# Four modulation units of the second layer multiplied in the first layer's attention, not after its router

**Profiler page.** How to read it: one execution, slowest core, us unless ns; L and a number is a source line. 1 busy time by engine, 2 the same in 40 slices (tenths; PEclk the granted TensorE clock), 3 DMA queues, 4 the chain that set the end, 5 groups by cost and what they waited for, 6 DMA issues and landing times. The chain is left out here.

```text
span 2078.8 us, 22585 instructions
## 1 busy us (share of the span) xinstructions
PE 1733.4 (83%) x7512; PEld 917.4 (44%) x7512; DVE 592.6 (29%) x1405; ACT 539.7 (26%) x1227; POOL 364.3 (18%) x313
## 2 busy tenths in 40 slices
PE   5999899898887888788849999989778878888772
PEld 3456565554333333333325556554534343344430
DVE  1120678223111111111141127861311111112114
ACT  2101456521112111112131025663121121112112
POOL 2000862010111011111130029320110111111111
PEclk7999999997999999999979999999789999999996
DMA  9323443025999889999971333310359999999993
GB/s 339 136 86 117 162 140 99 1 113 208 381 401 404 357 330 387 398 407 390 384 238 61 116 128 132 134 55 21 111 212 367 391 405 408 398 412 382 396 412 134
DMA packets 91383, 527.56 MB, mean 254 GB/s; under 512 B 13840, under 2 KB 20080, under 8 KB 66736
## 3 DMA queue, kind: packets, MB, share of 16 engines
q1 hardware_dynamic: 72720, 489.43, 59.8%
q0 software_dynamic: 13040, 24.58, 3.8%
q10 hardware_dynamic: 5552, 12.65, 1.6%
HBM read 521.11 MB, written 23.86 MB: 262 GB/s over the span
## 5 line engine op out<-in xcount | busy, mean ns | idle before, releaser
L1062 PE MATMUL ps<-ring,arena 128*64 128x512 f32 x2928 | 706.5, 641 | 161.5 <-DMA ring<-in_w_exp_up 141.4
L1062 PEld LDWEIGHTS ps<-ring,arena 128*64 128x64 f32 x2928 | 278.3, 147 | 546.7 <-issue 523.7
L810 PE MATMUL ps<-ring,hT 128*128 128x512 f32 (+1 forms) x1024 | 366.0, 516 | 0.8 <-ACT hT L1260 0.8
L810 PEld LDWEIGHTS ps<-ring,hT 128*128 128x128 f32 x1024 | 193.4, 191 | 157.4 <-issue 147.1
L551 DVE TENSOR_TENSOR arena<-ps,arena 64x512 f32<-64x512 f32 (+1 forms) x64 | 44.3, 693 | 691.8 <-ACT arena L1345 472.3
L771 POOL DMA_INDIRECT yexp_d<-arena,masks x64 | 59.3, 927 | 930.0 <-DVE arena L559 930.0
L1345 ACT ACTIVATE arena<-ps 128x512 f32<-128x512 f32 x64 | 38.2, 597 | 618.6 <-PE ps L1062 590.1
L1337 ACT ACTIVATE arena<-ps,modc 128x128 f32<-128x128 f32 x256 | 96.2, 456 | 62.5 <-PE ps L1050 61.2
L810 PE MATMUL ps<-arena,probsT 128*128 128x64 f32 x768 | 104.0, 281 | 7.4 <-ACT probsT L1252 6.4
L810 PEld LDWEIGHTS ps<-arena,probsT 128*128 128x128 f32 x768 | 97.8, 200 | 14.9 <-ACT probsT L1252 10.7
L909 PE MATMUL ps<-arena,hT 128*128 128x512 f32 x192 | 101.3, 639 | 3.3 <-issue 3.3
(11 more groups left out here) (193 smaller groups left out, 1521.2 us busy)
## 6 DMA issues: line engine op xcount, KB each, us to landing
ring<-in_w_exp_gate SPq DMA_DIRECT2D x64, 2048.0 KB, 14.4
ring<-in_w_exp_up SPq DMA_DIRECT2D x64, 2048.0 KB, 18.9
ring<-in_w_exp_down SPq DMA_DIRECT2D x64, 2048.0 KB, 10.3
ring<-in_w_ada SPq DMA_DIRECT2D x24, 2048.0 KB, 8.7
ring<-in_w_in SPq DMA_DIRECT2D x8, 2048.0 KB, 21.2
ring<-in_w_out SPq DMA_DIRECT2D x4, 2048.0 KB, 7.9
ring<-in_w_in SPq DMA_DIRECT2D x6, 1024.0 KB, 5.7
xn_d<-arena ACTq DMA_DIRECT2D x8, 512.0 KB, 2.6
```

The source lines that it names most:

```text
L810: last = pe.matmul(out, lhs(k), rhs(k), start=(k == 0), stop=(k == n - 1))
L1062: last = [pe.matmul(outs[c][HALF * c:HALF * c + HALF, :], lhs(k)[:, 0:HALF], rhs(c, k), start=(k == 0), stop=(k == n - 1), tile_position=( ...
```

**Timings so far.**

| | before |
|---|---|
| median of 3 runs | 2079.45 us (2075.99 to 2081.71) |
| span of the profiled execution | 2078.8 us |
| TensorE busy | 1733.4 us (83%) |
| VectorE busy | 592.6 us (29%) |
| ScalarE busy | 539.7 us (26%) |
| GpSimd busy | 364.3 us (18%) |
| HBM read | 521.11 MB |
| mean DMA rate | 254 GB/s |
| TensorE waiting for expert weights (up projection) | 141.4 us |

**Reference program.**

```
ca = jax.nn.silu(c)
for l in range(DEPTH):
    mod = ca @ w_ada[l] + b_ada[l]
    sh1, sc1, gt1, sh2, sc2, gt2 = [m[:, None, :] for m in jnp.split(mod, 6, axis=-1)]
    h = rms_norm(x, g_norm1[l]) * (1.0 + sc1) + sh1
    proj = h @ w_in[l]
    ...
    mix = jnp.concatenate([ya, yb, yc, yd], axis=-1) @ w_out[l]
    x = x + gt1 * mix
    h2 = rms_norm(x, g_norm2[l]) * (1.0 + sc2) + sh2
    x = x + gt2 * hier_moe(h2, w_router_group[l], w_router_expert[l],
                           w_exp_gate[l], w_exp_up[l], w_exp_down[l])
return rms_norm(x, g_final)
```

**Patch.** The second layer's units 0 to 3 are appended to the first layer's list of units for the attention, which so has twelve; the list after the router is empty. In both layers a unit is now multiplied every third step. In the order of loads the four units stand ahead of the output projection's two.

```diff
-ADA_STEP = 4
+ADA_STEP = 3
...
-ADA_LATER = [[(l, u) for u in range(NORM1_UNITS, UNITS_ADA)] for l in range(DEPTH)]
-ADA_NEXT = [[(l + 1, u) for u in range(NORM1_UNITS) if l + 1 < DEPTH] for l in range(DEPTH)]
+ADA_LATER = [[(l, u) for u in range(NORM1_UNITS, UNITS_ADA)] + [(l + 1, u) for u in range(NORM1_UNITS) if l + 1 < DEPTH] for l in range(DEPTH)]
+ADA_NEXT = [[] for l in range(DEPTH)]
```

**Forecast.** TensorE was taken as short of time in the first layer's attention, busy 190.58 of 210 us. Sum: 2079.5 + 14.5 (four units there) - 3.4 (router stretch) = 2090.6 us; predicted 2090 us, range 2081 to 2096.

**After the run.** New time over old: 1.0071, so slower.

The changed kernel takes 2092.34 us (median of six runs, 2090.45 to 2096.4) against 2080.58 us for the kernel before beside it (six runs). The ratio is 1.0071, with a 95% interval of 1.0048 to 1.0095: slower by 14.8 us, between 10.0 and 19.8. The ratio goes by fast runs alone: one run of the kernel before, 2104.16 us, was in a slower state and is left out of it, so 14.8 us is more than the 11.8 us between the two medians.

The account below looks back on a forecast made before the run.

Parts of the forecast that it names:

- The direction and the time: Whole kernel: 2090 us, 2081 to 2096; slower by over 0.3% given chance 0.72, within 0.3% 0.20, faster 0.08.
- Four units add 16.0 us to TensorE, 1.5 us of it vanish in its waits: First layer's attention: four moved units at 4.00 us of TensorE work each, less 1.5 us hidden in waits, +14.5 us.
- The closer spacing in the second layer counts as nothing: Second layer's attention: its eight units stay, only closer together, counted as no time.
- The removal after the router brings 3.4 us, not the 19 us that the units occupy: First layer, last logits to first expert product: units sit mostly in TensorE's waits for VectorE's routing, so -3.4 us.
- The earlier weights bring nothing more: First layer's experts: first product waits 1.50 us for ScalarE, not for a load, so earlier weights gain nothing.
- a gain of 21.8 us from the head start: Expert stream at 384 GB/s: strongest way to faster, gaining the four 2 MB units' whole head start, giving 2072 us.

**Why the prediction was right in its time and wrong in three of its terms.**

The main cause of the slower time is the closer spacing of the units in the attention (one every third step instead of every fourth), more than the four units that were moved. With the spacing alone changed, and the four units left after the router, the kernel took 2093.06 us, 1.0061 of before (1.0035 to 1.0086): by its time as slow as the whole change, 2092.34 us, 1.0071 (1.0048 to 1.0095). With the four units moved, but the second layer at its old spacing and no more units than before in the first steps of the first layer's attention, it took 2084.45 us, 1.0030 (1.0011 to 1.0048); the stages of its one trace add up to about +12 us, so between 6 and 12 us are left without the closer spacing. With the whole change and only the second layer back at the old spacing it took 2089.32 us, 1.0060 (1.0034 to 1.0086), which can't be told from the whole change.

The attention runs through three groups of heads, 16 steps each. In the first group TensorE sets the pace: it was busy 51.17 of 55.70 us before, VectorE 38.91. In the second group VectorE sets it wherever a step has no unit: it was busy 17.55 us of five such steps of 18.58 us together, while TensorE, when behind, did such a step in 2.99 us. The closer spacing puts a fifth unit into the first group and takes one out of the second. The first group got about 6 us longer, and the second got no shorter. The four units, added to that spacing, cost another 9.4 us in the first layer's attention, and their removal from behind the router gave 4.9 us back.

- **The direction and the time: right, in part by luck.** Forecast 2090 us (2081 to 2096), slower; measured 2092.34 us, 1.0071 of before (1.0048 to 1.0095). The terms that gave the forecast were of other sizes, as follows.

- **"Four units add 16.0 us to TensorE, 1.5 us of it vanish in its waits": the 16.0 us of work were right, the +14.5 us for them were not.** TensorE's busy time in that attention is 171.49 us at the closer spacing without them and 187.26 us with them. The 19.4 us of idle time were read from a window that begins 23 us ahead of the attention, which alone had 18.2 us, so that does little. In the whole change the first layer's attention took 206.60 and 204.74 us in two traces, against 187.65, 187.13 and 188.72 us with eight units at the old spacing: +17.8 us. But with its eight units at the closer spacing and none added, it took 196.26 us already (one trace), +8.4. So the four units cost about 9.4 us there. Three of them fell into the second group, which grew from 72.01 to 77.68 us, 5.7 us for 12.0 us of work, and one into the third, which grew from 62.05 to 66.73. With four units added to a second group that already had four, the attention took 204.13 us, +16.3, and nothing vanished. How much of a unit vanishes goes by how many units its group already holds.

- **The bank that two users share: not in the prediction.** At the closer spacing two steps of the attention have both the turn of a finished pair of heads and a unit's product, which write the same accumulator bank, and the products waited 4.0 us together until ScalarE had copied the heads out. The Trainium skill, Perfetto Trace Analysis, section Matmuls, advises that independent matmul groups rotate through different accumulator banks so that copying out overlaps the next product. The waits in this trace are of the kind that this would avoid, 2.18 us for the longest; no run here gives the product a bank of its own.

- **"The closer spacing in the second layer counts as nothing": wrong, and the step that failed.** The second layer's attention has the same work, and took 193.0 us at a spacing of three steps (mean of two traces, 192.87 and 193.15) against 186.7 us at four (mean of four, 184.47 to 188.52): +6.3 us. The TensorE clock isn't the reason: at the same mean granted clock of 0.94 it was 192.87 and 193.15 us against 187.10 and 186.56. Its first group went from 54.9 us with four units to 60.8 us with five, its second took 70.53 us with three units, and 68.05 to 71.76 us with four. In the first layer the closer spacing cost the 8.4 us above, which the prediction has no term for. Together that is +14.7 us by the stages; by the time of the kernel with the spacing alone changed it is 12.7 us.

- **"The removal after the router brings 3.4 us, not the 19 us that the units occupy": right in kind, a little small.** The stretch fell from 38.4 us (mean of three traces with the units) to 33.5 us (mean of four without), 4.9 us. The units occupied 18.3 us of TensorE there by their rows. TensorE's work fell from 29.70 to 14.07 us and was replaced by waits for VectorE's routing. The estimate rests on a single trace with the units, 37.51 us; other executions had 38.46 and 39.26.

- **"The earlier weights bring nothing more": not contradicted.** The first expert waited 1.5 us for ScalarE and for no weight, before and after. A kernel without the four units, whose expert weights also came early, had an expert stage of 510.88 us; the kernel before, whose weights come late, had 511.68 and 507.82. With the units in the attention the stage took 505.58 to 507.93 us, so a gain of up to about 4 us isn't excluded. The way in which the kernel might have become faster, a gain of 21.8 us from the head start, did not come about.

By stages the sum is +8.4 + 9.4 + 6.3 - 4.9 = +19.2 us (the spacing in the first layer, the four units, the spacing in the second layer, the router), where the prediction had +14.5 + 0 - 3.4 = +11.1. The timed difference, +14.8 us (10.0 to 19.8), lies between the two. Stages with identical work differ between single traces by several us (the stretch between the layers 212.9 to 219.5 us, the expert stage of the second layer 498.5 to 502.5, the end after its last load 54.9 to 59.0), so the last few us are not assigned. The prediction's time came close because a cost that it left out was in part made up by one that it had too large, and by several us in stages that these runs do not assign.

The Trainium skill, Perfetto Trace Analysis, section Optimization Strategy, says that where the most-contended engine changes over time, interleaving the regimes may help. Here work was moved between regimes the other way round, and it did not help: it left a stretch in which TensorE mostly waits (busy 14.07 of 33.50 us without the units) for one in which TensorE is the busiest engine (169.44 of 187.65 us).

**What to carry to other kernels.**

Before work is moved off a stretch, ask which engine's chain sets the length of that stretch, and of the one that receives it: the four units' 16 us of TensorE work gave 4.9 us back between router and experts and cost 9 to 16 us in the attention, by which other units stood in the same group of steps. A periodic insertion into a software pipeline is part of the change when its period changes, also for the work that stays: count how many insertions fall into each regime, and which ones now meet another user of the same buffer in the same step. A side term may be as large as the main one, so try it alone.

**What the hardware showed that I had not expected.**

The granted TensorE clock falls although TensorE has hardly a gap. In the windows view of the changed kernel, three stretches of the first layer's attention one after the other:

```profile
304.00:329.50 25.50, 25.32 (x146) 15.25 (x144) 22.07 (x58) 16.99 (x45) 0.52 (x1) 1.00 0.40 144
329.50:333.00 3.50, 3.50 (x6) 1.44 (x6) 1.00 (x3) 0.00 (x0) 0.00 (x0) 0.51 0.40 169
333.00:350.00 17.00, 17.00 (x103) 11.30 (x101) 14.22 (x38) 10.58 (x28) 0.00 (x0) 1.00 0.33 125
```

TensorE was busy 25.32 of 25.50 us at full clock, then got half of it (0.51 in the mean, 1.2 of 2.4 GHz) for 3.5 us, and the full clock again: four score products took 3.63 us there instead of 1.98. The last work before the fall were the sixteen one-column products of a unit's turn into column form:

```profile
327.54 2.08 PE L848 MATMUL ps<-cst,tmp 128*64 128x1 f32 x16
329.55 3.63 PE L909 MATMUL ps<-arena,hT 128*128 128x512 f32 x4
```

Behind other such turns the score products were slower too (four took 2.49 us at 287.19 us), but not behind all (1.98 us at 344.59). Such dips fall differently from execution to execution. With the same four units in the second group of the second layer's attention, that group took 68.05 us at a mean granted clock of 1.00 in the kernel before and 71.76 us at 0.90 in the one with the old spacing in its second layer, so a stage of 70 us can't be compared between two traces to better than 3 or 4 us without its clock beside it.
